# One decoder layer on one core: the relative-position table goes to DRAM in one GpSimd transfer instead of sixteen of SyncE

## What was changed

The sixteen stores leave SyncE's queue. One store of the same bytes, 8 partitions with each repeated 128 times, is issued by GpSimd right behind the making of the table. The two waits for the store count one transfer instead of sixteen.

```diff
@@ sync
-                sp.wait_ge(bias_row, NBUCKETS)
-                for x in range(P // NH):
-                    own = slice(x * NH, (x + 1) * NH)
-                    sp.dma_start(bias_rows[:, own, :], R[own, :].unsqueeze(1).to_broadcast([NH, NH, RW])).then_inc(bias_out, 16)
                 sp.wait_ge(nat_ready, NT)
                 for n in range(U_ITEMS):
                     if n >= 2:
@@ sync
-                sp.wait_ge(bias_out, 16 * (P // NH))
+                sp.wait_ge(bias_out, 16)
                 for s in range(2):
                     sp.wait_ge(slab_lo, POOL_PIECES + KD - 1 + s)
@@ gpsimd
                 pool.wait_ge(bias_row, NBUCKETS)
+                pool.dma_start(bias_rows, R[0:NH, :].unsqueeze(1).to_broadcast([NH, P, RW])).then_inc(bias_out, 16)
                 gp.tensor_copy(new_bias[:, :], R[:, 255:256]).then_inc(table_made, 1)
@@ scalar
-                act.wait_ge(bias_out, 16 * (P // NH))
+                act.wait_ge(bias_out, 16)
```

## The program it belongs to

```python
def rel_bucket(dist):
    max_exact = N_BUCKETS // 2
    d = jnp.maximum(dist, 1).astype(jnp.float32)
    large = max_exact + (jnp.log(d / max_exact) / math.log(MAX_DISTANCE / max_exact)
                         * (N_BUCKETS - max_exact)).astype(jnp.int32)
    return jnp.where(dist < max_exact, dist, jnp.minimum(large, N_BUCKETS - 1))

def attend(q, k_sel, v_sel, sel_pos, q_pos, rel_bias):
    ...
    logits = jnp.einsum('bqcgd,bqkcd->bqcgk', qg, k_sel).astype(jnp.float32) * HEAD_DIM ** -0.5
    dist = q_pos[None, :, None] - sel_pos
    bias = rel_bias[rel_bucket(jnp.maximum(dist, 0))].astype(jnp.float32)
    ...
    probs = jax.nn.softmax(jnp.where(valid, logits + bias, -jnp.inf), axis=-1)
    out = jnp.einsum('bqcgk,bqkcd->bqcgd', probs.astype(v_sel.dtype), v_sel)

def reference(...):
        u, q, k, v, qi, ki, wi, gates = project_in(hp, ln1[l], w_in[l])
        a_pool = pool_mixer(u, 0, 0, pool_w[l], pool_scale[l])
        a_attn = prompt_sparse_attention(q, k, v, qi, ki, wi, rel_bias)
        hp = merge_ffn(hp, a_pool, a_attn, gates, w_pool_proj[l], w_attn_proj[l], w_out[l], ln2[l], w_gate_up[l], w_down[l])
```

## Where the time went without the edit

| what | before |
|---|---|
| time, median of 3 runs | 1606.7 us (1606.58 to 1607.98) |
| the profiled execution: time, span | 1606.7 us, 1605.0 us |
| TensorE matmul busy | 1534.9 us (96%) |
| VectorE, ScalarE, GpSimd busy | 964.5, 572.7, 606.2 us |
| mean granted TensorE clock | 0.983 |
| DMA | 87.60 MB, mean 55 GB/s |

### Its profile

The page is one execution under the profiler, slowest core; times in us unless marked ns, Lnnn a source line. Parts: engine busy times, 40 slices in busy tenths (PEclk is TensorE's granted clock), DMA queues, the critical chain, the costliest instruction groups (busy, mean ns, idle before and its releaser), DMA issues.

```text
span 1605.0 us, 25832 instructions
## 1 busy us (share of the span) xinstructions
PE 1534.9 (96%) x9489; PEld 1378.1 (86%) x9489; DVE 964.5 (60%) x2173; ACT 572.7 (36%) x1171; POOL 606.2 (38%) x548
## 2 busy tenths in 40 slices
PE   6998999989998898999999999999999999999997
PEld 5863566658995666999999999999999999999996
DVE  6327989898996665132537745555554455555545
ACT  4324354335315555212434522313224223132233
POOL 4111019284544221111122825537336255273350
PEclk9999999997998999999999999999999999999999
DMA  5431011141210012221012201102102011021002
GB/s 176 108 102 53 21 41 27 37 115 47 53 40 2 1 37 63 80 68 59 27 40 79 80 20 61 52 27 78 50 29 78 20 58 52 26 78 50 28 13 107
DMA packets 91556, 87.60 MB, mean 55 GB/s; under 512 B 17046, under 2 KB 82214, under 8 KB 91469
## 3 DMA queue, kind: packets, MB, share of 16 engines
q1 hardware_dynamic: 83671, 75.45, 15.4%
q0 software_dynamic: 2688, 8.39, 1.8%
q10 hardware_dynamic: 5118, 2.69, 0.6%
HBM read 78.30 MB, written 8.45 MB: 54 GB/s over the span
## 4 chain that ended last, share of the span: by engine, by line
PE 57%; DVE 1%; POOL 1%; issue 1%; ACT 0%; DMA 0%; DVEq 0%; POOLq 0%
PE banks L2010 27%; PE banks L2107 15%; PE banks L108 13%; PE banks L1967 0%; PE banks L1948 0%; PE banks L2124 0%; DVE yo L2584 0%; POOL wL L2158 0%; DMA out_dram<-yo 0%; ACT XH L2226 0%; POOL hnL_lo L2171 0%; DVE hnL_hi L2439 0%; POOL dL L2155 0%; POOL T4L L2171 0%; ACT sH L2219 0%
## 5 line engine op out<-in xcount | busy, mean ns | idle before, releaser
L2158 POOL TENSOR_TENSOR wL<-w_raw,wH 128x512 fp32r<-128x512 f32 x176 | 231.2, 1330 | 315.1 <-ACT wH L2269 314.0
L2010 PE MATMUL banks<-hnH,wH 128*128 128x344 f32 x704 | 225.9, 321 | 2.2 <-POOL wL L2158 0.8
L2010 PE MATMUL banks<-hnH,wL 128*128 128x344 f32 x704 | 224.7, 319 | 0.0
L2571 DVE TENSOR_TENSOR resid<-resid,banks 128x344 f32<-128x344 f32 x264 | 132.0, 511 | 96.8 <-PE banks L2107 96.8
L2107 PE MATMUL banks<-aH,dH 128*128 128x344 f32 x528 | 169.2, 320 | 0.0
L2107 PE MATMUL banks<-aH,dL 128*128 128x344 f32 x528 | 169.1, 320 | 0.0
L2107 PE MATMUL banks<-aL,dH 128*128 128x344 f32 x528 | 168.2, 319 | 0.0
L1463 DVE TENSOR_SCALAR_CACHE_REDUCE pta<-SC,thr 128x384 uint8<-128x384 f32 (+4 forms) x160 | 144.0, 930 | 2.2 <-POOL SC L905 0.2
L2269 ACT ACTIVATE wH<-w_raw 128x512 fp32r<-128x512 f32 x176 | 109.6, 626 | 73.3 <-PE banks L2010 40.5
L2010 PEld LDWEIGHTS banks<-hnH,wH 128*128 128x128 f32 x704 | 132.2, 188 | 3.2 <-issue 1.9
L2010 PEld LDWEIGHTS banks<-hnH,wL 128*128 128x128 f32 x704 | 132.2, 188 | 0.0
(11 more groups left out here) (408 smaller groups left out, 3638.3 us busy)
## 6 DMA issues: line engine op xcount, KB each, us to landing
w_raw<-in_w_gate_up_dram SPq DMA_DIRECT2D x22, 1024.0 KB, 5.0
d_raw<-in_w_down_dram SPq DMA_DIRECT2D x11, 1024.0 KB, 4.9
big<-in_w_in_dram SPq DMA_DIRECT2D x12, 512.0 KB, 4.0
W<-in_x_prompt_dram SPq DMA_DIRECT2D x8, 512.0 KB, 5.6
slab_raw<-in_w_in_dram SPq DMA_DIRECT2D x8, 512.0 KB, 4.2
x_nat<-in_x_prompt_dram SPq DMA_DIRECT2D x8, 512.0 KB, 4.2
slab_raw<-in_w_out_dram SPq DMA_DIRECT2D x8, 512.0 KB, 3.8
out_dram<-yo SPq DMA_DIRECT2D x8, 512.0 KB, 3.5
```

The lines of the kernel that those rows point to most:

```text
L2010: last = mm(out, W_[w][s][:, i * P:(i + 1) * P], x_of(x)(i), start=start and i == 0 and j == 0, stop=stop and i == HALF - 1 and j == 2)
L2158: gp.tensor_tensor(wL[s].rearrange("p (k n) -> p k n", k=HALF), quadrant(x, *HOME[name]), f32(wH[s]).rearrange("p (k n) -> p k n", k=HALF) ...
L2571: V.tensor_tensor(resid[:, m, chunk(DOWN_ORDER[o])], resid[:, m, chunk(DOWN_ORDER[o])], ps[:, 4 + n % 4, 0:CH], ALU.add).then_inc(y_done, 1)
```

## On the chip

The kernel now needs 0.79% more time.

| | before | after |
|---|---|---|
| time, median of 5 runs | 1606.7 us (1604.32 to 1610.47) | 1619.2 us (1617.08 to 1622.18) |
| ratio | | 1.0079 (95% interval 1.0058 to 1.0098) |
| profiled execution: time, span | 1606.7 us, 1605.0 us | 1623.3 us, 1621.3 us |
| mean granted TensorE clock | 0.983 | 0.981 |

The change costs 12.5 us. The profiled execution after lies 4 us above its median, so its places in time are compared in the first stage, where the loss arises.

What follows compares the result with a forecast made beforehand. The prediction took TensorE's matmuls to set the pace from about 47 to 110 us. Its terms, minus 0 for SyncE and plus 0 for GpSimd, summed to 0 on 1606.7 us: forecast 1606.7 us, range 1604.0 to 1610.0 us.

Steps and rivals of the forecast that it cites:

- SyncE's 16 us free nothing: SyncE's queue, stores from 62.16 us: the 16 us that leave it free nothing anything waits for; minus 0.
- GpSimd has the time: GpSimd from 46.7 us: issuing the transfer takes an estimated 8 to 9 us, within 44.53 us of idling; plus 0.
- The table lands near 65 to 75 us: DMA: data start 15 us earlier; about 125 engine-us shared by eight engines is 16 us; readers come hundreds of microseconds later.
- It overlaps the last token loads, which have slack: First stage: the transfer overlaps token loads standing two tiles ahead of use, so a few microseconds' delay stays hidden.
- The rival that was named: One engine for 125 us delays gathers, about 1660 us; milder, GpSimd held at 91 us, 1610 to 1620 us; slower 0.14.

## Review

### Why the prediction was wrong

The prediction was no change, 1606.7 us, and the kernel became 12.5 us slower (ratio 1.0079, 1.0058 to 1.0098), beyond the range's end of 1610.

**Main cause.** The single transfer reads its 1.57 MB from eight neighbouring SBUF partitions, 0 to 7, and so takes 37.1 us to land. During that time ScalarE's stores of keys and values are stuck or late, ScalarE's in-order work behind them is late, and TensorE starves in the first stage (2.55 us from 55 to 62 us, 5.46 us from 78 to 94 us), which ends 12.1 us later. Reading the same rows from partitions 0, 9, ... 63, with queue, place and size unchanged, brought the landing to 13.8 us and the kernel to 1606.91 us against 1607.88 us before (ratio 1.0000, 0.9988 to 1.0011). With ScalarE's stores left out and the transfer still slow (35.6 us) the kernel took 1606.54 us (ratio 1.0004).

**"SyncE's 16 us free nothing": right.** SyncE's queue stood idle from 78 to 110.92 us before. With GpSimd's transfer reading from spread partitions these 16 us were gone from SyncE, and the time was the same.

**"GpSimd has the time": right, with its price too high.** The prediction scaled the issue from gathers of 128 lines to 8 to 9 us. It held GpSimd 1.33 us. GpSimd idled 55.53 us behind it.

**"The table lands near 65 to 75 us": wrong, the first step that failed.** It took the engine time of the sixteen old stores, 125 engine-us, and carried it to the single one. The old ones read in turn from all 128 partitions; the new one takes every byte from eight. Its guess that eight engines would share the work was about right (241 engine-us in 34.4 us are 7 at a time); the engine time itself was not. A 4,608-byte packet took 739 ns from partitions 0 to 7 and 186 ns from 0, 9, ... 63, and a 1,536-byte packet in SyncE's queue 232 ns against 65. So the engine time doubled to 248 engine-us (for the table's own packets alone, 241 against 107) and the table landed at 83.6 us. The Trainium skill, in "SBUF — State Buffer", section "Door 1: The DMA port swizzle", has the rule: transfers reach SBUF through 16 ports that are picked by partition number, and partitions 0 to 7 lie behind two of them, partitions 0, 9, ... 63 behind eight. By its 27.2 GB/s a port, two ports would need an estimated 29 us for 1.57 MB. The trace agrees as far as it goes: the packets from 0 to 7 ran for 34.4 us, 46 GB/s, and those from 0, 9, ... 63 for 11.2 us, 141 GB/s, a factor of 3 where the port count alone would give 4. No run here shows the ports themselves.

**"It overlaps the last token loads, which have slack", at a cost of 0: right for those loads, but it left out ScalarE's stores, the second step that failed.** The token load took 23.1 us in place of 4.9 and nothing waited for it. The stores had no such slack. Their issue blocks ScalarE (4.56 and 4.49 us in place of 0.72 and 1.95), and two tiles later ScalarE waits until they have landed (11.81 us). The prediction looked at who waits for the moved transfer, and not at who shares the DMA engines with it. In "DMA: Bandwidth & Descriptors", section "Queues, rings and completion order", the Trainium skill says that a DMA engine goes round its queues and takes several descriptors from one before it turns to the next. The trace has what that would give: small stores that took about 2 us alone took 20.3 us to land beside the 739 ns packets.

**The place.** Issued by GpSimd at 66.0 us instead of 46.5, the slow transfer cost 0.18% (0.06 to 0.30) and not 0.79%. Issued by SyncE at 62.2 us it cost 0.14% (-0.03 to 0.30), at 46.5 us 0.43% (0.27 to 0.59). So moving the transfer earlier, which the prediction put at nothing, was a large part of the loss. It is so only while the transfer is slow: with spread source partitions the early place was free. Why the later place is that much milder is not settled. At the later place ScalarE's wait for a landing was 7.2 us (GpSimd) and 1.6 us (SyncE) in place of 11.81; but with SyncE's early transfer it was 2.5 us, and that run was the slower of the two by SyncE, so this wait alone does not order the losses. How much is due to GpSimd's queue stays open. Of the sixteen stores issued by GpSimd no run was made.

**The rival that was named** (one engine for 125 us, gathers held up behind it, 1660 us, or GpSimd held at 91 us, 1610 to 1620 us) had the right side and, in its milder form, the right size, by the wrong way: the gathers started 12.1 us late because TensorE's projection, which they wait for, was late, and GpSimd was held for no more than 1.33 us.

**The clock.** Of the 12.1 us, 8.6 us are TensorE idle. Behind its idle time from 87.2 to 90.4 us the granted clock stood at 0.50 (1.2 GHz) from 89 to 95 us, on 4.61 us of work, and at 0.87 on the 1.00 us that follows, against 1.00 before. An estimate from these is 0.50 x 4.61 + 0.13 x 1.00 = 2.4 us more, so that 1.1 us are not accounted for. The two stretches after:

```profile
89.00:95.00 6.00, 4.61 (x15) 4.03 (x16) 4.86 (x10) 4.48 (x12) 0.00 (x0) 0.50 0.16 49
95.00:96.00 1.00, 1.00 (x5) 0.77 (x5) 0.98 (x2) 0.21 (x1) 0.00 (x0) 0.87 0.00 0
```

### What to carry to other kernels

When many small transfers become one, compare which SBUF partitions each byte is read from. A broadcast out of a few neighbouring partitions can take far longer than the same bytes from spread ones (37.1 against 13.8 us here), and another choice of equal rows costs nothing. Before a transfer is called free because its readers come late, list the transfers in flight beside it, and those stores above all that an in-order compute engine issues and whose landing it waits for.

### What was not expected of the hardware

Sources of equal content gave the same instruction two speeds: the same 336 packets of 4,608 bytes took a median of 739 ns from partitions 0 to 7 and 186 ns from partitions 0, 9, ... 63. GpSimd's queue made one packet of three 1,536-byte lines where SyncE's queue made one of each. The issue of a 128 KB store held ScalarE for 4.56 us while the slow transfer was in flight, against 0.45 us for such a store at 60.74 us in the kernel before.
